# Prompt attention: the value product of two heads behind one weight load, and a new order for the turns that share one PSUM bank

**Profiler page.** The page is one execution under the profiler, slowest core; times in us unless marked ns, Lnnn a source line. Parts: engine busy times, 40 slices in busy tenths (PEclk is TensorE's granted clock), DMA queues, the critical chain, the costliest instruction groups (busy, mean ns, idle before and its releaser), DMA issues. The chain is left out here.

```text
span 1156.0 us, 16386 instructions
## 1 busy us (share of the span) xinstructions
PE 1061.8 (92%) x6188; PEld 721.7 (62%) x6188; DVE 570.6 (49%) x1275; ACT 412.9 (36%) x975; POOL 241.7 (21%) x298
## 2 busy tenths in 40 slices
PE   6999989999997999999997998799999999999980
PEld 3643334444454777777785565487878787878860
DVE  4406699999987866666846551314111111111114
ACT  2325534878454545455631333211111111111114
POOL 4741116643411000000004210011212121212110
PEclk9999989999995999999998899799999999999995
DMA  8600000010192311111011761599999999999928
GB/s 267 227 20 1 1 18 1 1 42 0 38 231 85 130 45 47 43 51 55 20 56 64 292 232 67 201 379 337 326 337 343 335 344 333 343 334 342 285 31 320
DMA packets 51342, 191.42 MB, mean 166 GB/s; under 512 B 10926, under 2 KB 13950, under 8 KB 41029
## 3 DMA queue, kind: packets, MB, share of 16 engines
q1 hardware_dynamic: 39583, 142.71, 34.8%
q0 software_dynamic: 11536, 47.71, 14.6%
q10 hardware_dynamic: 158, 0.16, 0.1%
HBM read 162.49 MB, written 28.19 MB: 165 GB/s over the span
## 5 line engine op out<-in xcount | busy, mean ns | idle before, releaser
L1562 PEld LDWEIGHTS ps<-mem 128*128 128x128 f32 x2048 | 236.5, 194 | 16.8 <-issue 16.8
L1562 PE MATMUL ps<-mem 128*128 128x96 f32 x2048 | 235.9, 277 | 0.8 <-DVE mem L2577 0.8
L1638 ACT ACTIVATE mem<-ps 128x512 f32<-128x512 f32 (+7 forms) x340 | 150.1, 480 | 229.2 <-PE ps L1355 62.1
L2136 DVE TENSOR_SCALAR_CACHE_REDUCE mem<-mem 128x768 bf16<-128x768 f32 (+2 forms) x134 | 166.5, 1286 | 0.0
L1403 PE MATMUL ps<-mem 128*128 128x256 f32 x512 | 118.3, 384 | 1.9 <-DVE mem L2425 1.1
L1568 PE MATMUL ps<-mem 128*96 128x512 f32 x256 | 117.6, 602 | 2.5 <-DVE mem L2569 2.5
L2569 DVE TENSOR_TENSOR mem<-mem,ps 128x192 f32<-128x192 f32 x32 | 11.4, 355 | 212.8 <-ACT mem L2012 212.8
L1022 POOL DMA_INDIRECT h_rows<-mem x32 | 46.5, 1454 | 295.9 <-DVE mem L2584 295.9
L1403 PEld LDWEIGHTS ps<-mem 128*128 128x128 f32 x512 | 95.8, 192 | 15.9 <-DVE mem L2441 2.4
L2012 ACT ACTIVATE mem<-ps 128x192 f32<-128x192 f32 x32 | 10.6, 332 | 262.5 <-PE ps L1562 262.5
L1568 PEld LDWEIGHTS ps<-mem 128*96 128x96 f32 x256 | 39.0, 162 | 57.1 <-issue 51.2
(11 more groups left out here) (308 smaller groups left out, 1460.7 us busy)
## 6 DMA issues: line engine op xcount, KB each, us to landing
mem<-in_expert_w_gate SPq DMA_DIRECT2D x32, 1024.0 KB
mem<-in_expert_w_up SPq DMA_DIRECT2D x32, 1024.0 KB
mem<-in_expert_w_down SPq DMA_DIRECT2D x32, 1024.0 KB
mem<-in_x_prompt SPq DMA_DIRECT2D x16, 512.0 KB, 4.2
mem<-in_w_in SPq DMA_DIRECT2D x3, 2048.0 KB, 10.8
h_rows<-mem SPq DMA_DIRECT2D x8, 512.0 KB, 2.6
xn_rows<-mem SPq DMA_DIRECT2D x8, 512.0 KB, 2.9
mem<-h_rows SPq DMA_DIRECT2D x8, 512.0 KB, 5.3
```

The costliest lines, as they stand in the source:

```text
L1562: ins = mm(ps[:, 2 + s, j * CAP:(j + 1) * CAP], wgu[w][:, j // 2, k, (j % 2) * P:(j % 2 + 1) * P], xgT[:, s, k, :], start=(k == 0), stop=( ...
L1638: return fn(out, in_, ACT.Copy, scale=scale)
L2136: v.tensor_scalar(bufs[a % 3][0:R, 0:w], sc, mid[:, a:a + 1], None, ALU.is_ge, ALU.add, accum_out=cnt[:, a:a + 1]).then_inc(step, 1)
```

**Timings so far.**

- time, median of 3 runs: 1157.05 us (1151.5 to 1157.98)
- the profiled execution, its own time: 1157.81 us
- its span: 1156.0 us
- mean granted TensorE clock: 0.957
- busy: TensorE matmul / VectorE / ScalarE / GpSimd: 1061.8 / 570.6 / 412.9 / 241.7 us
- value product of the prompt (L1367): 576 instructions, first to last start: 352.2 to 593.9 us

**Reference program.**

```python
def sparse_attend(q, ksel, vsel, valid):
    B, T, H, Dh = q.shape                       # H = 8 heads, Dh = 64
    qg = q.reshape(B, T, N_KV_HEADS, H // N_KV_HEADS, Dh)      # 2 groups x 4 heads
    s = jnp.einsum('btkgd,btnkd->btkgn', qg, ksel, preferred_element_type=jnp.float32) * (HEAD_DIM ** -0.5)
    s = jnp.where(valid[:, :, None, None, :], s, -jnp.inf)
    p = jax.nn.softmax(s, axis=-1)
    o = jnp.einsum('btkgn,btnkd->btkgd', p.astype(vsel.dtype), vsel)
    return o.reshape(B, T, H * Dh)
...
        hp = hp + jnp.concatenate([pool_o, attn_o], axis=-1) @ w_out[l]
        hp = hp + hier_moe(rms_norm(hp, norm_ffn_g[l]), *moe_args)
```

**Change tried.** The value product is done once for two heads: at an even h `p_v` does nothing, at an odd h it multiplies the same block of V by the turned probabilities of heads h - 1 and h, 256 columns instead of 128, so V is loaded half as often. The turned probabilities of two heads are kept side by side; for tiles 4 to 7 this takes a second buffer (`PTB`), which lies where the first block of cached sample values (`Vin[0]`) was loaded, so that this load moves behind the prompt's tiles. In the list, `OT` moves from behind `V` of head 0 to behind the first probability turn of head 1, and `XR` 0 from behind `V` of head 2 to behind the first probability turn of head 2. ScalarE waits for the value product of the pair before it writes the probabilities of the next pair.

```diff
--- before.py
+++ after.py
@@ -246,7 +246,7 @@
         zslots = cut(NBLK * 16, None, I32)
         at[0] = region
         Sm = cut(4 * 1024, (2, 2, 1024))
-        PT = cut(2 * 1024, (2, 8, P))
+        PTA = cut(2 * 1024)
         hb = cut(2 * D, (2, D))
         x2 = cut(2 * D, (2, D))
         x2T = cut(D, (KC, P))
@@ -292,6 +292,7 @@
         Vin = [row_buffer(sc_at + 2 * SLOTS * P), row_buffer(sel_at), row_buffer(sel_at + SLOTS * P),
                last_rows.rearrange("p (s d) -> p s d", d=P)]
         zrow = mem[:, sc_at + 3 * SLOTS * P:sc_at + 3 * SLOTS * P + P]
+        PTB = mem[:, sc_at + 2 * SLOTS * P:sc_at + 3 * SLOTS * P]
         Vnew = mem[0:ST, spare_at:spare_at + SB * P].rearrange("t (b n) -> t b n", b=SB)
         assert at[0] <= TOTAL
 
@@ -387,6 +388,12 @@
         over_raw, over_id, over_pad = rcut(OVB, I32), rcut(OVB), rcut(OVB)
         over_w = rcut(1)
         assert rt_at[0] <= 1400
+
+        def turned_probs(i, g):
+
+            if i < 4:
+                return PTA[:, 1024 * g:1024 * (g + 1)].rearrange("p (j h q) -> p j h q", j=4, h=2)
+            return (PTA, PTB)[g].rearrange("p (j h q) -> p j h q", j=8, h=2)
 
         def scv(i):
 
@@ -497,11 +504,11 @@
                 turned, summed, later = [], [], []
                 if out >= 0:
                     summed += {0: [], 1: [("OP", out, 0)], 2: [("OP", out, 1)], 3: [("OP", out, 2)]}[h]
-                    later += {0: [("OT", out)]}.get(h, [])
+                    turned += {1: [("OT", out)]}.get(h, [])
                 if old >= 0:
-                    turned += {3: [("XR", old, 1)]}.get(h, [])
+                    turned += {2: [("XR", old, 0)], 3: [("XR", old, 1)]}.get(h, [])
                     summed += {0: [("OP", old, 3)]}.get(h, [])
-                    later = {0: [("SQ", old)], 1: [("NM", old)], 2: [("XR", old, 0)], 3: [("LG", old)]}[h] + later
+                    later = {0: [("SQ", old)], 1: [("NM", old)], 2: [], 3: [("LG", old)]}[h]
                 tasks += [("T", i, h, 0)] + turned + step("S", i * PAIRS + h + 1) + [("T", i, h, 1)]
                 tasks += summed + [("V", i, h)] + later
         i = NT - 1
@@ -986,7 +993,6 @@
             pool.wait_ge(masks_ready, 1)
             past(Kin, ck_rows, 0, K_in)
             past(Kin, ck_rows, 1, K_in)
-            past(Vin, cv_rows, 0, V_in)
             pool.wait_ge(admitted, 1)
             link(pool.tensor_tensor(sT[0:SR, :], sT[0:SR, :], sG[0:SR, :], ALU.add))
             spread = smask[0:SR, 0:PAST].rearrange("r (s p) -> r p s", s=SLOTS)
@@ -999,6 +1005,7 @@
             tiles_out(pool, h_out, NT)
             tiles_out(pool, x2_out, NT)
             past(Kin, ck_rows, 2, K_in)
+            past(Vin, cv_rows, 0, V_in)
             for p in range(1, NPAIR):
                 for b in (2 * p + 1, 2 * p + 2):
                     if b < SB:
@@ -1356,15 +1363,18 @@
                     ins.then_inc(filled[f"2bPT{part}"], 1)
 
             def p_v(i, h):
-                if h == 0 and i:
+                if h % 2 == 0:
+                    return
+                if h == 1 and i:
                     pe.wait_ge(o_kept, i)
-                for c in range(0, i + 1, 4):
-                    for g in range(NKV):
-                        copied(pe, "2b", f"PT{pt_use['T', i, h, g, c]}", ("T", i, h, g, c))
+                for hh in (h - 1, h):
+                    for c in range(0, i + 1, 4):
+                        for g in range(NKV):
+                            copied(pe, "2b", f"PT{pt_use['T', i, hh, g, c]}", ("T", i, hh, g, c))
                 for j in range(i + 1):
                     for g in range(NKV):
                         half = slice(HD * g, HD * (g + 1))
-                        ins = mm(ps[half, 6, h * P:(h + 1) * P], V[:, j, half], PT[:, g, j, :],
+                        ins = mm(ps[half, 6, (h - 1) * P:(h + 1) * P], V[:, j, half], turned_probs(i, g)[:, j].rearrange("p h q -> p (h q)"),
                                  start=(j == 0), stop=(j == i))
                 ins.then_inc(av_done, 1)
 
@@ -1924,13 +1934,13 @@
                         n = min(4, i + 1 - c)
                         part = pt_use[t + (c,)]
                         take(act, "2b", f"PT{part}", t + (c,))
-                        if i or h:
-                            act.wait_ge(av_done, i * PAIRS + h)
-                        copy(PT[:, g, c:c + n, :], ps[:, 4 + part, 0:n * P].rearrange("p (j q) -> p j q", q=P))\
+                        if i or h >= 2:
+                            act.wait_ge(av_done, i * (PAIRS // 2) + h // 2)
+                        copy(turned_probs(i, g)[:, c:c + n, h % 2, :], ps[:, 4 + part, 0:n * P].rearrange("p (j q) -> p j q", q=P))\
                             .then_inc(emptied[f"2bPT{part}"], 1)
                 elif kind == "V":
                     if t[2] == PAIRS - 1:
-                        act.wait_ge(av_done, (i + 1) * PAIRS)
+                        act.wait_ge(av_done, (i + 1) * (PAIRS // 2))
                         if i:
                             copied(act, "2b", "M", ("OT", i - 1))
                         copy(Osb, ps[:, 6, :]).then_inc(o_kept, 1)
```

**Outcome.** The edit cost 0.75% of the run time.

The changed kernel takes 1162.99 us (median of 7 runs, 1162.03 to 1169.01) against 1157.05 us (7 runs, 1151.5 to 1158.07); the ratio is 1.0075 with a 95% interval of 1.0052 to 1.0097. It is slower. The ratio is taken over all the runs of both kernels and isn't that of the two medians, which is 1.0051. One run of the pairs with the old list took 2133.84 us at a granted clock of 1.00 and one of the kernel before 1556.13 us at 0.647; these two slow runs are in no ratio.

What follows compares the result with a forecast made beforehand. TensorE was taken to bound the prompt's tiles, busy 236 of 247 us. Product savings of about 3 us, losses of about 5 and 1.5 us and 2 us of vanished waits were summed as about +4 us: 1161 us, within 1153 to 1167.

Steps and rivals of the forecast that it cites:

- the sum, +4 us: Whole kernel: the forecast's total of savings and new waits, about +4 us, passed on by the later stages.
- The product itself: Value products of the prompt's tiles: one 256-column instruction for two of 128 saves 9 ns, about 3 us over 288 instructions.
- The gap behind the projection: Tiles 4 to 7: head 1's second probability turn starts as late as before, head 0's product is paid again, about 5 us.
- The second pair of a tile: Turn of the residual's second half: about 0.5 us new wait for bank 7 against 0.25 saved, some 1.5 us with tiles 2 and 3.
- The waits that were to go, 2 us: Waits ahead of the router and of copies in tiles 0 and 1 disappear, minus 2 us.
- The moved load: Load of the first cached sample values, moved behind the prompt's tiles: has room before its first use.
- The outright slow case: Whole kernel: 1168 us if longer idle gaps lower the granted clock or the moved load delays the sample keys.
- The fast case: Whole kernel: 1152 us if the chain of VectorE and ScalarE moves forward with TensorE.

**Why the prediction was nearly right, and where it missed.**

The prediction was 1161 us, in a range of 1153 to 1167, with "within 0.5%" as the likeliest case at 0.53 and slower at 0.32. The kernel took 1162.99 us, 0.75% slower by the ratio (0.52% to 0.97%) and 0.51% by the medians: the time lies in the range, but the case that came was the second likeliest, by a narrow margin, and the sum, +4 us, was too small.

**The main cause.** TensorE does less work and waits more, because the single product of an even head had filled a gap that other engines' chains leave in TensorE's work. In tiles 3 to 7 the value products fell from 29.95 to 27.55 us and TensorE's idle time rose from 2.25 to 11.80 us, and the stretch grew by the difference, 7.1 us (179.04 to 186.17). From the first scores on, with tiles 0 to 2, the products fell from 39.0 to 34.7 us and the idle time rose from 8.1 to 21.1. With products still paired, but ScalarE's square sum moved behind its copies and the turns that use bank 7 moved behind the scores, tiles 3 to 7 took 178.17 us and the time was back at a ratio of 1.0007. So the loss is waiting that the single products had covered, not the paired product.

**The product itself** was said to save 9 ns for each pair of instructions, about 3 us and a little more at the half clock. It saved 4.3: an instruction of 256 columns takes 113 ns to the next (32 of them 3.63 us in tile 7), where two of 128 columns took 60 to 62 ns each (32 of them 1.92 us). In tiles 3 to 7, at a granted clock of 1.00, it saved 2.4 us where 9 ns for each of the 240 paired instructions give 2.2. The other 1.9 us came in tiles 0 to 2, partly at 0.50, where the forecast was too small.

**The gap behind the projection** was the heart of the prediction: without the product of head 0 the second probability turn of head 1 starts as late as before, because VectorE's add and ScalarE's square, table load, root and copies stand ahead of it, and the product is paid again at head 1, 1.0, 1.2, 1.4 and 1.3 us in tiles 4 to 7. In tile 5 that turn started 8.36 us after the projection in the kernel before and 8.37 in the changed one, and it was 8.37 with pairs in the old list and 8.37 with single products in the new list. Neither list nor pairing moves it. With the square sum behind the copies it came at 7.00 us. From the first turn of head 0 to the first of head 2 tiles 4 to 7 grew by 1.07, 1.27, 1.49 and 1.51 us. This step was right, and so was its size: 5.3 us against 4.9. Tiles 2 and 3, which had no such term, grew there by another 0.7 us.

The Trainium skill, "ScalarE: Activation LUTs", in "What ACT_TABLE_LOAD costs", gives about 1283 ns for such a load, and the 1.28 us in the changed kernel's trace agree with it. The page adds a drain of about 1380 ns for each switch to a different set, and the trace differs: the load began 0.02 us after the square's last instruction ended, and the root 0.01 us after the load.

**The second pair of a tile** was said to cost 0.25 us net in each, some 1.5 us in all, as the turn of the residual waits about 0.5 us for bank 7. Those waits were 0.50 to 0.70 us in tiles 2 to 6. Over the second half of tiles 4 to 6 the difference was only -0.1, +0.1 and +0.3 us, because the cheaper product pays for most of it, but in tile 7 it was +1.2. That was not seen: the turn of the residual's first half had moved ahead of the scores, and in tile 7 VectorE has three selection pieces between its last add and the norm, so this turn stood 1.19 us:

```profile
582.38 0.63 PE L1418 MATMUL ps<-mem 128*128 128x128 f32 x4 [1.19 <-DVE mem L2460]
```

Over tiles 2 to 7 these second halves grew by 1.3 us, so that the term of 1.5 us came out right by luck. With single products the same move cost a wait of 3.06 us and 4.6 us of tile 7, and with only this turn put back the kernel took 1156.41 us, a ratio of 0.9996.

**The waits that were to go, 2 us**, were the step that failed, in what takes their place. They did go: the 0.7 us ahead of the router, and of the 2.4 us of the value product for copies all but 0.9, 2.15 us in all. But in tiles 0 and 1 the turns of the probabilities then wait for ScalarE's exponentials instead, 5.5 us against 1.9, for which the sum had no term. The longest of these waits, in tile 1:

```profile
364.65 0.69 PE L1362 MATMUL ps<-mem 128*128 128x128 f32 x2 [2.12 <-ACT mem L1929]
```

The chain from scores over mask and maximum to exponential was about as long as before (in tile 0 the first turn starts 1.92 us after the first scores in both; the turn above starts 3.97 us after its scores, and 4.37 in the kernel before), and the product of the even head had filled it too. It is the same mechanism as in tiles 4 to 7, and the prediction had it for these but not for the small tiles. Up to the first router logits the changed kernel took 66.28 us against 66.79 and so looks 0.5 us faster, but this is the clock: it came back from 0.50 to 1.00 23.0 us after the first scores instead of 25.9. The kernel before with only the cache load moved, where it came back after 22.9 us, took 65.16 us there. Against that the changed kernel lost 1.1 us where 2 were to be won.

**The moved load** was said to have room. In the changed kernel's trace TensorE waited 0.77 and 0.60 us for sample keys and that stretch took 0.75 us more, but with the load alone moved it took 29.91 us against 30.40 before. The granted clock stood at 0.50 for 12.4, 6.9 and 11.7 us of it, in this order, and over all profiles the stretches with more of this time are the longer ones. So no cost of the move is shown, and at most 0.75 us is open.

**The other ways.** The outright slow case named a granted clock lowered by longer gaps. It did not happen: after 370 us the clock stood at 1.00 through all prompt tiles, with gaps up to 1.50 us. The fast case needed the chains of VectorE and ScalarE to move forward with TensorE; behind the projection they stayed where they were, 8.37 us from its start to the second turn against 8.36.

**What to carry to other kernels.**

Before work is taken from a busy engine, ask what it stands between. If another engine's chain, begun earlier, ends right behind it, then removing it leaves a wait, and merging it with a later piece makes that piece longer for nothing; measure from the start of the chain to the work that needs its end, not the busy share. Fusing two products is worth its nanoseconds only together with moving that chain or putting other work in the gap: with both done it won 0.9 us in tiles 3 to 7, of 2.4 us less product work. A list that was laid out around the single pieces has to be laid out again: here each half of the change alone (1169.69 us for pairs in the old list, 1160.72 us for single products in the new one), and both together, lost, while pairs with two further moves came out even. Single products with those two moves were not run.

**What the runs showed of the hardware.**

A wait of 3.06 us of TensorE, between a busy stretch and more work, was followed by a lower granted clock: in the kernel with the new list and single products it was 0.50 from 577 to 579 us and 0.69 from 579 to 581. The turn behind the wait took 1.09 us instead of the 0.63 in the changed kernel and the scores of that head 2.98 us instead of 1.99, so tile 7 grew by 4.6 us and not by 3. With that one turn put back there was no such wait, and the clock stayed at 1.00 in these tiles. The windows of the kernel with the wait (stretch: length, TensorE busy and its instructions, granted clock, share and GB/s of the DMA engines):

```profile
575.00:577.00 2.00, 0.00 (x0) 0.95 0.00 0
577.00:579.00 2.00, 1.82 (x6) 0.50 0.61 229
579.00:581.00 2.00, 2.00 (x8) 0.69 0.85 295
581.00:583.00 2.00, 2.00 (x15) 1.00 0.00 0
```

The levels are 1.2 GHz at 0.50 and 2.4 GHz at 1.00. The many waits of 0.5 to 1.5 us in the changed kernel left the clock at 1.00.
